# Convolution tiles of neighbouring pieces interleaved, and a tanh buffer for z

### What does this kernel compute?

```python
h = rms_norm(x, g_pre)                       # x: (4, 4096, 1024)
q, k, v, z_a, cb, cc, cx, z_c, ga, gc = jnp.split(h @ w_in, idx, axis=-1)
o = diff_attention(q, k, v, lam, slopes)     # 4 heads, two causal softmax maps each
o = rms_norm(o, subln_gain) * (1.0 - lam_init)
y_attn = (o.reshape(B, S, ATTN_WIDTH) * jax.nn.silu(z_a)) @ w_attn_o
u = causal_depthwise_conv(cc * cx, conv_w)   # width 3
y_conv = ((cb * u) * jax.nn.silu(z_c)) @ w_conv_o
y = jax.nn.sigmoid(ga + b_a) * y_attn + jax.nn.sigmoid(gc + b_c) * y_conv
out = x + rms_norm(y @ w_out, g_post)
```

### Which lines change?

Four things change. The fill queue takes a piece's cc and cx, then cb and zc of the piece before. The tanh of z goes to a buffer of its own instead of one shared with the convolution gate. The output norm folds the factor 1/l into the root's argument (its constant sqrt(128) goes into the gain), so GpSimd does one operation instead of two. The merge's bank counter starts where the fill's stood instead of at 0.

```diff
+        tz_off = take(2 * K)
+        tz = reg(tz_off, 2 * K, F32)
...
-            p.op("dve", lambda e: e.tensor_scalar(out=gainb, in0=gainb, scalar1=float(0.5 * (1.0 - LAM_INIT)), scalar2=None, op0=ALU.mult),
+            p.op("dve", lambda e: e.tensor_scalar(out=gainb, in0=gainb, scalar1=float(0.5 * (1.0 - LAM_INIT) * math.sqrt(128.0)), scalar2=None, op0=ALU.mult),
...
                 def bend():
-                    flush_chain(("tt", tb))
-                    p.op("act", (lambda e: e.activation(out=tt_[tb], in_=bank(bk), func=AF.Tanh, scale=0.5)),
-                         reads=[("bank", bk)], writes=[("tt", tb)])
-                    p.op("dve", (lambda e: e.scalar_tensor_tensor(out=szf, in0=tt_[tb], scalar=1.0, in1=bank(bk), op0=ALU.add, op1=ALU.mult)),
-                         reads=[("tt", tb), ("bank", bk)], writes=[("sz", tb)])
+                    p.op("act", (lambda e: e.activation(out=tz, in_=bank(bk), func=AF.Tanh, scale=0.5)),
+                         reads=[("bank", bk)], writes=[("tz",)])
+                    p.op("dve", (lambda e: e.scalar_tensor_tensor(out=szf, in0=tz, scalar=1.0, in1=bank(bk), op0=ALU.add, op1=ALU.mult)),
+                         reads=[("tz",), ("bank", bk)], writes=[("sz", tb)])
...
         def conv_tiles(c):
-            out = [halo_tile(c)]
+            out = []
...
-            return out
+            return [(out[4 * nth:4 * nth + 2], out[4 * nth + 2:4 * nth + 4]) for nth in range(4)]
...
+        held = []
         for c in range(4):
-            for tile_ in conv_tiles(c):
-                fill.add(tile_)
+            fill.add(halo_tile(c))
+            for pair, gates in conv_tiles(c):
+                for tile_ in pair + held:
+                    fill.add(tile_)
+                held = gates
+        for tile_ in held:
+            fill.add(tile_)
...
             def rstd():
-                p.op("dve", (lambda e: e.tensor_tensor(out=MS, in0=SS, in1=R[:, 0:4], op=ALU.mult)),
-                     reads=[("ss", ob, qb) for qb in range(4)] + [("rl", ob)], writes=[("ms0", ob)])
-                p.op("dve", (lambda e: e.tensor_scalar(out=MS, in0=MS, scalar1=1.0 / 128, scalar2=EPS, op0=ALU.mult, op1=ALU.add)),
-                     reads=[("ms0", ob)], writes=[("ms", ob)])
+                p.op("dve", (lambda e: e.scalar_tensor_tensor(out=MS, in0=L[:, 0:4], scalar=128.0 * EPS, in1=SS, op0=ALU.mult, op1=ALU.add)),
+                     reads=[("ss", ob, qb) for qb in range(4)] + [("l", ob)], writes=[("ms0", ob)])
+                p.op("dve", (lambda e: e.tensor_tensor(out=MS, in0=MS, in1=L[:, 0:4], op=ALU.mult)),
+                     reads=[("ms0", ob), ("l", ob)], writes=[("ms", ob)])
                 p.op("pool", (lambda e: e.tensor_tensor(out=RS, in0=MS, in1=S_NEGH, op=ALU.pow)),
-                     reads=[("ms", ob), ("negh",)], writes=[("rs0", ob)])
-                p.op("pool", (lambda e: e.tensor_tensor(out=RS, in0=RS, in1=R[:, 0:4], op=ALU.mult)),
-                     reads=[("rs0", ob), ("rl", ob)], writes=[("rs", ob)])
+                     reads=[("ms", ob), ("negh",)], writes=[("rs", ob)])
...
-        bctr = [0]
+        bctr = [fill.turn]
```

More of the change, by code:

```diff
@@ L423, in build_program @@
         p.place(("wz",), wz_off, 8 * K)
+        p.place(("tz",), tz_off, 2 * K)
         for i in range(NR):
```

### Where does the old version spend its time?

One profiled execution on the slowest core, in us unless ns is written; L12 is line 12 of the kernel. 1 busy time (PEld: TensorE's weight loads), 2 busy tenths in 40 slices (PEclk: granted clock), 3 DMA queues, 4 the chain that ended last, 5 costly groups with the idle time before them and its releaser, 6 DMA issues.

```text
span 835.0 us, 16481 instructions; the slowest of 8 cores (826.2 to 835.0 us)
## 1 busy us (share of the span) xinstructions
PE 769.4 (92%) x5900; PEld 414.3 (50%) x5900; DVE 377.7 (45%) x834; ACT 425.8 (51%) x640; POOL 129.3 (15%) x157
## 2 busy tenths in 40 slices
PE   5899999999999898897999999999889999999996
PEld 1454554445555555554555555555434444444442
DVE  3656655413455535544446454554542222222344
ACT  3355444266776665665666776667312222222443
POOL 1100000100000110000200011010133333332564
PEclk9999999999999998999999999999999999999999
DMA  8954330530000030000300002000094222220496
GB/s 189 243 164 140 122 110 18 80 73 2 2 3 1 2 51 2 2 2 1 52 1 2 2 14 40 2 1 2 14 176 101 38 38 38 38 38 1 148 303 255
DMA packets 18561, 52.43 MB, mean 63 GB/s; under 512 B 2705, under 2 KB 3089, under 8 KB 18226
## 3 DMA queue, kind: packets, MB, share of 16 engines
q0 software_dynamic: 7776, 16.78, 12.7%
q1 hardware_dynamic: 10562, 34.34, 12.6%
q10 hardware_dynamic: 144, 0.26, 0.1%
HBM read 59.76 MB, written 8.39 MB: 82 GB/s over the span
## 4 chain that ended last, share of the span: by engine, by line
PE 78%; ACT 7%; DVE 6%; issue 6%; DMA 2%; POOL 1%; DVEq 0%; ACTq 0%; POOLq 0%
PE psum L1255 13%; PE psum L732 12%; PE psum L1008 11%; PE psum L635 10%; PE psum L948 7%; PE psum L621 7%; PE psum L1308 7%; PE psum L1262 6%; ACT arena L977 6%; PE psum L777 3%; PE psum L598 2%; DMA arena<-w_wide 2%; DVE arena L1041 1%; DVE arena L881 1%; ACT arena L879 1%
## 5 line engine op out<-in xcount | busy, mean ns | idle before, releaser
L977 ACT ACTIVATE arena<-psum 128x1024 bf16<-128x1024 f32 (+1 forms) x348 | 268.6, 840 | 104.8 <-PE psum L948 104.3
L1008 PE MATMUL psum<-arena 128*128 128x130 bf16 x2176 | 161.1, 223 | 10.6 <-DVE arena L989 5.1
L1008 PEld LDWEIGHTS psum<-arena 128*128 128x128 bf16 x2176 | 129.0, 99 | 69.5 <-issue 63.3
L732 PE MATMUL psum<-arena 128*128 128x512 bf16 x512 | 123.2, 379 | 3.2 <-DVE arena L1041 1.3
L1255 PE MATMUL psum<-arena 128*128 128x512 bf16 x512 | 117.4, 383 | 3.4 <-DVE arena L870 3.4
L948 PE MATMUL psum<-arena 64*128 64x512 bf16 (+3 forms) x640 | 90.8, 353 | 23.2 <-ACT arena L977 22.6
L1267 ACT ACTIVATE arena<-psum,arena 128x512 f32<-128x512 f32 x64 | 44.0, 688 | 126.8 <-PE psum L1255 126.8
L1271 DVE SCALAR_TENSOR_TENSOR arena<-arena,psum 128x512 f32<-128x512 f32 x64 | 43.9, 687 | 117.2 <-PE psum L1262 117.2
L635 PE MATMUL psum<-arena 128*128 128x512 bf16 x384 | 88.6, 379 | 0.0
L1255 PEld LDWEIGHTS psum<-arena 128*128 128x128 bf16 x512 | 50.4, 99 | 65.0 <-issue 5.8
L621 PE MATMUL psum<-arena 128*128 128x512 bf16 x256 | 65.7, 402 | 6.3 <-DVE arena L568 4.4
(11 more groups left out here) (88 smaller groups left out, 620.8 us busy)
## 6 DMA issues: line engine op xcount, KB each, us to landing
arena<-x_perm SPq DMA_DIRECT2D x48, 512.0 KB, 5.9
arena<-w_chunk POOLq DMA_DIRECT2D x40, 256.0 KB, 4.9
out_own<-arena SPq DMA_DIRECT2D x15, 512.0 KB, 4.3
arena<-w_y POOLq DMA_DIRECT2D x8, 256.0 KB, 5.7
arena<-wo_r POOLq DMA_DIRECT2D x1, 2048.0 KB, 23.1
arena<-w_wide POOLq DMA_DIRECT2D x4, 256.0 KB, 10.8
arena<-w_wide POOLq DMA_DIRECT2D x1, 1024.0 KB, 13.4
arena<-gpost SPq DMA_DIRECT2D x1, 512.0 KB, 6.3
```

What stands on the lines that cost most here:

```text
L732: p.op("pe", (lambda e: e.matmul(bank(bk), lhsT=lhs(kc), rhs=rhs(kc), start=(kc == 0), stop=(kc == n - 1))), reads=rd, writes=[("bank", bk)])
L977: p.op("act", (lambda e, a0=a0, a1=a1, c0=c0, c1=c1, bias=bias: e.activation(out=PT[sl][:, a0:a1, c0 * 128:c1 * 128], in_=psum[:, a0:a1, c ...
L1008: p.op("pe", (lambda e, kd=kd, m=m, cb=cb, acc=acc, first=first, vj=vj: e.matmul(acc, lhsT=PT[sl][:, 2 * kd + m, cb * 128:(cb + 1) * 128], ...
```

### What were the times without the change?

| | |
|---|---|
| median of 3 runs | 835.11 us (833.67 to 836.79) |
| the profiled execution's own time | 836.54 us |
| its span on the slowest core (core 1) | 835.0 us |
| spans of the eight cores | 826.2 to 835.0 us |
| PE busy, of the span | 769.4 us (92%) |
| ACT busy | 425.8 us (51%) |
| DVE busy | 377.7 us (45%) |
| POOL (GpSimd) busy | 129.3 us (15%) |
| the chain that ended last: PE / ACT / DVE / POOL | 78% / 7% / 6% / 1% |
| PE busy, 187 to 300 us | 104.24 of 113 us, granted clock 0.97 |
| PE busy, 300 to 400 us | 86.48 of 100 us, granted clock 0.93 |
| PE busy, 400 to 500 us | 91.75 of 100 us, granted clock 1.00 |
| PE busy, 500 to 584 us | 77.87 of 84 us, granted clock 1.00 |

### What was expected?

PE was taken to bound the kernel, busy 769.4 of 835.0 us, so only its idle time could be won back: 3 + 1 + 2 = 6 us off 835.1 gives 829.1 us, range 823.5 to 835 us.

### What happened to the run time?

Run time went down by 1.5%.

| | before | after |
|---|---|---|
| median, all timed runs | 835.29 us (833.67 to 836.79, 4 runs) | 822.78 us (822.22 to 867.04, 4 runs) |
| ratio | | 0.9847, 95% interval 0.9827 to 0.9867 |
| profiled execution: own time, span of the slowest core | 836.54, 835.0 us | 822.22, 820.6 us |
| spans of the eight cores | 826.2 to 835.0 us | 815.3 to 820.6 us |
| mean granted clock of the cores | 0.981 to 0.990 | 0.989 to 0.993 |

The kernel became 1.5% faster, 12.5 us by the medians.

A forecast was written before the change was run, and what follows sets the result against it.

The forecast's parts named there:

- 3 us for PE out of ACT's 8.9 us of waits: Attention: z's tanh no longer waits for the convolution gate, exps come earlier, and PE wins back about 3 us.
- About 1 us from interleaving in attention: Attention: taps get two more tiles of time, fewer are forced out ahead of cb's eviction or a mask; about 1 us.
- The prediction's way to a slower kernel: Later masks and exps cost 8 us in attention, handoff gives 2, tanh nothing: 841 us; slower by over 0.5%: 0.08.
- About 2 us at the handoff: Attention to merge: with zc, cb, zc last, DVE has less ahead of cb, whose bank the merge awaits; about 2 us.
- The GpSimd operation, "PE seldom feels it": Output norm: one GpSimd operation less shortens a wait of DVE that PE seldom feels; no term in the sum.
- The bank counter: Merge start: changes nothing, since the fill's turn is already a multiple of eight and merges meet the same banks.

### Why was the prediction right in direction and too small?

The kernel took 822.8 us where 829.1 was forecast, just below the range of 823.5 to 835 us.

**The main cause.** The tanh of z wrote a buffer that the convolution gate on DVE had still to read. ACT takes its instructions in the program's order, so its exps stood behind the tanh (in the rows below they start at 392.76 us, right behind it), and PE's QK matmuls behind the exps. The longest such wait in the kernel before, on its core 1 (L790 tanh of z, L977 exp, L948 QK, L889 gate):

```profile
391.43 0.68 DVE L889 SCALAR_TENSOR_TENSOR arena<-arena 128x512 bf16<-128x512 f32 x1
392.27 0.60 ACT L790 ACTIVATE arena<-psum 128x512 f32<-128x512 f32 x1 [4.20 <-DVE arena L889]
392.76 2.06 ACT L977 ACTIVATE arena<-psum 128x512 bf16<-128x512 f32 x4
...
394.96 1.03 PE L948 MATMUL psum<-arena 64*128 64x512 bf16 x4 [3.29 <-ACT arena L977]
```

With a buffer of its own for the tanh as the only change, and every engine's order left as it was, the kernel took 825.24 us, ratio 0.9877 (0.9836 to 0.9918), against 0.9847 for the whole change. So about 10 of the 12.5 us come from this wait, which occurs four times, and from the time at 1.2 GHz that went with it.

**Step that failed: 3 us for PE out of ACT's 8.9 us of waits.** The prediction named this mechanism and put it first, but took PE's share as a third, "since fill hides part of a late exp". The trace of the kernel before had the share itself. Of the four waits of the tanh, three (1.54, 1.54 and the 4.20 us above) were followed by a stall of QK. These are the two shorter ones, again on core 1:

```profile
281.98 0.60 ACT L790 ACTIVATE arena<-psum 128x512 f32<-128x512 f32 x1 [1.54 <-DVE arena L889]
...
283.64 0.39 PE L948 MATMUL psum<-arena 64*128 64x512 bf16 x2 [1.44 <-ACT arena L977]
...
338.30 0.60 ACT L790 ACTIVATE arena<-psum 128x512 f32<-128x512 f32 x1 [1.54 <-DVE arena L889]
...
339.95 0.39 PE L948 MATMUL psum<-arena 64*128 64x512 bf16 x2 [1.44 <-ACT arena L977]
```

Together 1.44 + 1.44 + 3.29 = 6.2 us, twice the term of 3. The runs bear it out: with the buffer alone, attention, with 0.41 us taken off for each us at 1.2 GHz, fell from 420.3 - 8.4 = 411.9 us to 408.5 - 2.8 = 405.7 us, or by 6.2 us, and QK's waits for exps from 21.3 to 16.0 us. Fill hid only a third of the late exps, not two thirds.

**Step that was missing: the clock.** The sum counted waits and nothing behind them. On five of eight cores, which set the time, attention ran 20.5 us at 1.2 GHz. With the buffer alone it was 6.7 to 6.9 us on most cores and 10.2 to 10.3 us on the slowest. At 0.41 us each that is another 5.6 us on most cores and 4.2 us on the slowest; with the 6.2 us above, 10.4 us, close to the 10 us that the timed runs gained. This does not rest on one execution. Over the whole kernel, by mean clock and span, the slowest core ran 27 to 28 us at 1.2 GHz in the mean of the executions before, and 14.0 and 16.5 us in those of the two kernels with the buffer alone. The stretch from 300 to 400 us stood at a granted clock of 0.93 in the profile before, and it held the longest waits; it should have been a term of the sum. Which drop goes with which wait is shown in part only. On core 1, two of the six portions begin at a stall behind a tanh (the granted clock is 0.55 from 285 to 286 us and 0.66 from 394 to 395 us); that the others became fewer too is measured, but not explained.

**About 1 us from interleaving in attention: wrong, and alone it costs.** Done alone it made the kernel slower, 841.83 us, ratio 1.0082 (1.0059 to 1.0106): the gate now stands behind the next piece's taps, and the shared buffer held the tanh for 20.4 us instead of 8.9. With a buffer of its own for the tanh this route is closed, but masks still come later (waits of 10.2 us instead of 5.1). At full clock (0.41 us taken off for each us at 1.2 GHz), attention with both is about 1 us longer than with the buffer alone (406.4 to 407.2 us against 405.3 to 406.3). The prediction's way to a slower kernel, work placed elsewhere so that exps and masks come late, thus existed: the order alone made attention at full clock about 7 us longer (418.5 to 419.0 us on seven cores, against 411.9), and the buffer in the same change took most of that away.

**About 2 us at the handoff: right place and nearly the right size, without the clock.** The first merges' wait for the bank of the last cb fell from 3.4 to 2.0 us. The prediction had one product and perhaps the taps less ahead of cb's eviction on DVE. In fact cx's product went but a product of zc took its place, and what fell away is a gate and one of the three taps, 0.68 + 0.48 us. From the last QK to the output stage the kernel now takes 181.6 to 181.8 us on the two cores whose clock still falls once there, against 184.0 before: 2.3 us, of which about 0.8 is the norm's (182.5 us without it). On the other six cores the clock no longer falls, and they take 180.3 us, 3.7 us less than before. That last part was in no term.

**The GpSimd operation, "PE seldom feels it": put at nothing, and worth a little in the traces.** With the output norm changed alone the kernel took 833.97 us, ratio 0.9981 (0.9960 to 1.0001). Stages with the same time at 1.2 GHz were 0.6 us shorter in attention and 0.9 us shorter behind it. On top of the two other parts, attention at full clock fell from between 406.4 and 407.2 us to between 404.4 and 405.1 us, and the waits at masks from 10.2 to 8.2 us. That makes 1.5 to 3 us by the traces of one execution each; the timed ratios (0.9839 without this part, 0.9847 with it) don't show it.

**The bank counter: right.** When the fill queue is empty its turn stands at 104 in the old and in the new program, which is 13 x 8, so the merges start at bank 0 either way.

The whole sum: predicted 3 + 1 + 2 = 6 us; on core 1, 7.1 us at equal clock and 4.2 us of clock in attention and 3.7 us after it, 15.0 us. That core's span fell by 17.5 us, of which 2.5 us lie ahead of attention (first QK at 167.8 and 165.3 us). Over the cores that start moves both ways (163.3 to 167.8 us before, 163.4 to 166.9 after), and I take it for variation of the loads in stage 1; this was not tested. From the slowest core to the slowest core of the two profiled executions it is 14.4 us (after, that is core 6, which starts attention last and still has one portion behind it), and by the medians of all timed runs 12.5 us.

### What carries over to other kernels?

When an in-order engine feeds the bottleneck, look for its waits on a buffer that another engine still reads, however few they are: 8.9 us in four waits were worth 10 us, with the clock, and a buffer of 2 KB per partition ended them. Then follow each one in the timeline to the stall of the bottleneck behind it, instead of taking a share of their sum. Price a stall of PE with the drop of the clock that may follow it, not by its length alone (1.4 us for a drop here). And judge parts of a change together as well as alone: the same reordering was 0.8% slower with the shared buffer and no loss without it.

### What did the runs show of the hardware that was not expected?

Time at 1.2 GHz came in portions of about 3.4 us (0, 3.4, 6.9, 10.2, 13.7, 20.5 us in attention), and one cost 1.4 to 1.5 us. In the kernel before, on core 1, portions began in, or at most 1.5 us after, PE stalls of 1.4, 2.3, 3.3 and 3.4 us (at 285, 319, 394 and 609 us). A stall of 1.4 us at 340 us was followed by none, and the portions at 264.6 and 373.8 us follow no stall of more than 1.2 us. The same stall does not bring one each time either. With the output norm's edit alone and the same 3.4 us wait at the first merges, three cores lost a portion there (merge 171.9 to 172.1 us) and five did not (170.4 us). In one execution of the kernel before, cores 0 to 4 had six portions in attention and cores 5 to 7 had three, with nearly the same waits (PE 36.3 us in core 1, 36.7 us in core 7): two cores of one program differ by 4 us for this reason alone. What decides whether a stall brings a portion was not tested.
